# A chunked RWKV-7 scan on one core: the triangular inverse on 32-wide diagonal blocks in place of 64-wide heads

**Profile.** The page is one execution under the profiler, slowest core; times in us unless marked ns, Lnnn a source line. Parts: engine busy times, 40 slices in busy tenths (PEclk is TensorE's granted clock), DMA queues, the critical chain, the costliest instruction groups (busy, mean ns, idle before and its releaser), DMA issues. The chain is left out here.

```text
span 2908.7 us, 90329 instructions
## 1 busy us (share of the span) xinstructions
PE 2672.2 (92%) x39296; PEld 2128.5 (73%) x39296; DVE 1926.5 (66%) x3170; ACT 1408.9 (48%) x2125; POOL 297.7 (10%) x251
## 2 busy tenths in 40 slices
PE   5999988996999999997946999999999999999994
PEld 3455544665999999984526888888888888888882
DVE  4244147886555555634258888898888888899872
ACT  3211145774222222222224676667667667667753
POOL 0000000002211221113200010000000110000100
PEclk8999998997999999997977999999999999999997
DMA  3113125003212221125317999999999999999974
GB/s 124 40 43 124 55 101 213 1 1 80 55 48 55 76 55 48 47 84 187 117 58 281 328 320 322 330 338 321 323 331 328 320 326 321 324 346 321 318 263 161
DMA packets 283495, 547.81 MB, mean 188 GB/s; under 512 B 13376, under 2 KB 97088, under 8 KB 283168
## 3 DMA queue, kind: packets, MB, share of 16 engines
q1 hardware_dynamic: 274320, 508.63, 50.1%
q0 software_dynamic: 8848, 34.08, 4.5%
HBM read 490.24 MB, written 52.43 MB: 187 GB/s over the span
## 5 line engine op out<-in xcount | busy, mean ns | idle before, releaser
L1738 DVE SCALAR_TENSOR_TENSOR arena<-arena 128x1024 f16<-128x1024 f32 x768 | 898.2, 1219 | 49.6 <-ACT arena L1683 42.2
L1635 PE MATMUL ps<-arena 128*128 128x160 f16 x12288 | 857.4, 233 | 7.3 <-DVE arena L1773 4.2
L1635 PEld LDWEIGHTS ps<-arena 128*128 128x128 f16 x12288 | 853.8, 98 | 11.0 <-DVE arena L1773 4.6
L1683 ACT ACTIVATE arena<-arena 128x1024 f16<-128x1024 f32 x768 | 760.1, 1049 | 90.8 <-PE ps L1663 90.4
L879 PE MATMUL ps<-arena 64*64 64x32 f32 (+2 forms) x14080 | 500.9, 224 | 22.7 <-DVEq L1044 21.4
L879 PEld LDWEIGHTS ps<-arena 64*64 64x64 f32 x14080 | 481.7, 135 | 28.7 <-DVEq L1044 21.6
L1653 PE MATMUL ps<-arena 128*128 128x512 f16 x1536 | 342.6, 379 | 0.0
L387 PE MATMUL ps<-arena 128*128 128x512 f16 (+1 forms) x1584 | 285.7, 344 | 0.7 <-ACT arena L236 0.7
L1653 PEld LDWEIGHTS ps<-arena 128*128 128x128 f16 x1536 | 145.1, 98 | 176.9 <-DVE arena L1738 6.3
L387 PEld LDWEIGHTS ps<-arena 128*128 128x128 f16 x1584 | 154.9, 98 | 131.8 <-ACT arena L236 1.2
L1704 ACT ACTIVATE arena<-ps 128x160 f32<-128x160 f32 x256 | 77.8, 304 | 258.0 <-PE ps L1635 257.8
(11 more groups left out here) (227 smaller groups left out, 2770.2 us busy)
## 6 DMA issues: line engine op xcount, KB each, us to landing
arena<-w_gate SPq DMA_DIRECT2D x128, 1024.0 KB, 6.3
arena<-w_up SPq DMA_DIRECT2D x128, 1024.0 KB, 6.4
arena<-w_down SPq DMA_DIRECT2D x128, 1024.0 KB, 6.9
arena<-feat SPq DMA_DIRECT2D x120, 256.0 KB, 4.6
feat<-arena SPq DMA_DIRECT2D x20, 640.0 KB, 3.0
arena<-w_in SPq DMA_DIRECT2D x21, 512.0 KB, 3.9
arena<-tokens SPq DMA_DIRECT2D x20, 512.0 KB, 4.0
feat<-arena POOLq DMA_DIRECT2D x1, 7680.0 KB, 22.8
```

The costliest lines, as they stand in the source:

```text
L1635: ins = pe.matmul(ps[:, o:o + SLOTS], part(4 * c + 2 * w + k // 4, pw) [:, k % 4, f * P:(f + 1) * P], xT2[:, px, k], start=(k == 0 and i = ...
L1683: act.activation(split[k % SPLIT][:, q * PW:(q + 1) * PW], ring[k % RING][:, q * PW:(q + 1) * PW], ACT.Copy, scale=W_SCALE).then_inc(w_hi, 1)
L1738: v.scalar_tensor_tensor(split[k % SPLIT][:, WCH + q * PW:WCH + (q + 1) * PW], ring[k % RING][:, q * PW:(q + 1) * PW], W_SCALE, split[k % ...
```

**Timings so far.**

- median of 3 runs (lowest to highest): 2912.38 us (2907.59 to 2915.48)
- span of the profiled execution: 2908.7 us
- TensorE matmuls busy (share of the span): 2672.2 us (92%)
- TensorE weight loads busy: 2128.5 us (73%)
- VectorE busy: 1926.5 us (66%)
- ScalarE busy: 1408.9 us (48%)
- GpSimd busy: 297.7 us (10%)
- granted TensorE clock, mean (1 is full speed): 0.959

**Task.**

```python
def wkv7_scan(r, w, k, v, a, b, reverse):
    def step(S, inp):
        r_t, w_t, k_t, v_t, a_t, b_t = inp
        Sa = jnp.einsum('bhij,bhj->bhi', S, a_t)
        S = S * w_t[:, :, None, :] + Sa[..., None] * b_t[:, :, None, :] + v_t[..., None] * k_t[:, :, None, :]
        y = jnp.einsum('bhij,bhj->bhi', S, r_t)
        return S, y
    ...
    _, y = lax.scan(step, S0, (tm(r), tm(w), tm(k), tm(v), tm(a), tm(b)), reverse=reverse)
```

**Modification.** The levels are 1, 2, 4, 8, 16 in block size: the fp32 operands of the first five are kept as 32-wide diagonal blocks, four to a pair of heads, and each product is four matmuls on the diagonal 32x32 tiles of the array (`blocks`) in place of two on 64x64 tiles (`heads`). The moving columns of each halve. The last level joins two 32-wide blocks, by one 32x32 matmul a head and product. ScalarE copies the four diagonal 32x32 blocks of the pair products out of PSUM (`pair_diag`), VectorE copies the off-diagonal ones (`pair_off`) and the last level's result; GpSimd masks 32-wide operands, and copies the finished diagonal blocks into the 64-wide inverse that the state products read (`keep_diag`). The diff also uses two semaphores of an earlier stage again in the last stage of the kernel (not shown).

```diff
--- before.py
+++ after.py
-LEVELS = (1, 2, 4, 8, 16, 32)
+LEVELS = (1, 2, 4, 8, 16)
+HB = C // 2
+N_LVL = 2 * len(LEVELS) + 1
...
-        NL = len(LEVELS) - 1
+        WH = NI * HB
+        NL = len(LEVELS)
...
-        bm = [at(o2 + d * 2 * W, NI, 2, C) for d in range(2)]
-        o2 += 4 * W
+        bm = [at(o2 + d * W, NI, C) for d in range(2)]
+        o2 += 2 * W
         km = [at(o2 + d * 2 * W, NI, 2, C) for d in range(2)]
         o2 += 4 * W
-        inv = [at(o2 + d * W, NI, C) for d in range(2)]
-        o2 += 2 * W
         invT = [at(o2 + d * W, NI, C) for d in range(2)]
         o2 += 2 * W
-        prod_a = at(o2, 2 * (NL - 1), NI, C)
-        o2 += 2 * (NL - 1) * W
+        pair_diag = [at(o2 + d * WH, NI, HB) for d in range(2)]
+        o2 += 2 * WH
+        pair_off = [at(o2 + d * WH, NI, HB) for d in range(2)]
+        o2 += 2 * WH
+        inv = [at(o2 + d * WH, NI, HB) for d in range(2)]
+        o2 += 2 * WH
+        invT_diag = [at(o2 + d * WH, NI, HB) for d in range(2)]
+        o2 += 2 * WH
+        prods = at(o2, 2 * NL, NI, HB)
+        o2 += 2 * NL * WH
...
+        Q = [slice(HB * q, HB * q + HB) for q in range(4)]
+
+        def early(d, h):
+            return 2 * h + d
+
+        def late(d, h):
+            return 2 * h + 1 - d
...
+        def pair_block(d, q, s):
+            x = pair_banks(d, 0)[Q[q]].rearrange("p (a w b) -> p a w b", w=2, b=C)
+            return x[:, :, 0, s * HB:(s + 1) * HB]
...
+                def masked(g, d, levels):
+                    pool.wait_ge(diag_read[d], g + 1)
+                    for l in levels:
+                        pool.tensor_tensor(alv[d][:, l - 1], pair_diag[d],
+                                           lvl[:, NL * d + l:NL * d + l + 1, :].broadcast_to([P, NI, HB]),
+                                           ALU.mult).then_inc(lvl_masked[d], 1)
+
+                def keep_diag(g, d):
+                    pool.wait_ge(inv_ready[d], NL * g + NL)
+                    if g:
+                        pool.wait_ge(u_psum[d], 2 * g)
+                    for q in range(4):
+                        ins = pool.tensor_copy(invT[d][Q[q], :, q % 2 * HB:(q % 2 + 1) * HB], invT_diag[d][Q[q]])
+                    ins.then_inc(diag_kept[d], 1)
+
                 for g in range(NG):
-                    for levels in ((1,), range(2, NL + 1)):
+                    for levels in ((1,), range(2, NL)):
                         for d in range(2):
-                            pool.wait_ge(masks_ready[d], 3 * g + 2)
-                            for l in levels:
-                                pool.tensor_tensor(alv[d][:, l - 1], bm[d][:, :, 0],
-                                                   lvl[:, d, l:l + 1, :].broadcast_to([P, NI, C]),
-                                                   ALU.mult).then_inc(lvl_masked[d], 1)
+                            masked(g, d, levels)
+                    for d in range(2):
+                        keep_diag(g, d)
...
+                def blocks(out, lhsT, rhs):
+                    for q in Q:
+                        ins = pe.matmul(out[q], lhsT[q], rhs[q], start=True, stop=True)
+                    return ins
+
+                def blocks_turned(out, lhsT):
+                    for q in Q:
+                        ins = pe.matmul(out[q], lhsT[q], ident[q, q], start=True, stop=True)
...
-                        pe.wait_ge(masks_ready[d], 3 * g + 2)
+                        pe.wait_ge(masks_ready[d], 2 * g + 1)
                         for i in range(NI):
-                            ins = turned(at_bank(d, 0, i), invT[d][:, i])
+                            ins = blocks_turned(at_bank(d, 0, i, HB), invT_diag[d][:, i])
                         ins.then_inc(first_psum[d], 1)
                     for l in range(1, NL + 1):
                         for d in range(2):
                             pe.wait_ge(inv_ready[d], NL * g + l)
-                            pe.wait_ge(lvl_masked[d], NL * g + l)
+                            if l < NL:
+                                pe.wait_ge(lvl_masked[d], (NL - 1) * g + l)
                             for i in range(NI):
-                                ins = heads(packed(at_bank(d, 0, i, C // 2), l), alv[d][:, l - 1, i],
-                                            half_of(inv[d][:, i], l, d == 1))
+                                if l < NL:
+                                    ins = blocks(packed(at_bank(d, 0, i, HB // 2), l), alv[d][:, l - 1, i],
+                                                 half_of(inv[d][:, i], l, d == 1))
+                                else:
+                                    for h in range(2):
+                                        e, t = Q[early(d, h)], Q[late(d, h)]
+                                        ins = pe.matmul(at_bank(d, 0, i, HB)[t], pair_off[d][e, i], inv[d][e, i],
+                                                        start=True, stop=True)
                             ins.then_inc(ax_psum[d], 1)
...
                             for i in range(NI):
                                 x = prod(d, l)[:, i]
                                 if l < NL:
-                                    heads(packed(at_bank(d, 1, i, C // 2), l), invT[d][:, i], half_of(x, l, d == 1))
-                                ins = heads(packed(at_bank(d, 2, i, C // 2), l), x, half_of(invT[d][:, i], l, d == 0))
+                                    blocks(packed(at_bank(d, 1, i, HB // 2), l), invT_diag[d][:, i],
+                                           half_of(x, l, d == 1))
+                                    ins = blocks(packed(at_bank(d, 2, i, HB // 2), l), x,
+                                                 half_of(invT_diag[d][:, i], l, d == 0))
+                                else:
+                                    for h in range(2):
+                                        e, t = Q[early(d, h)], Q[late(d, h)]
+                                        ins = pe.matmul(at_bank(d, 2, i, HB)[e], x[t], invT_diag[d][t, i],
+                                                        start=True, stop=True)
                             ins.then_inc(xax_psum[d], 1)
...
+                                pe.wait_ge(diag_kept[d], g + 1)
...
                     for d in range(2):
+                        act.wait_ge(pairs_psum[d], 2 * g + 1)
+                        for q in range(4):
+                            ins = act.copy(pair_diag[d][Q[q]], pair_block(d, q, q % 2))
+                        ins.then_inc(diag_read[d], 1)
+                    for d in range(2):
                         act.wait_ge(first_psum[d], g + 1)
-                        act.copy(flat(inv[d]), bank(4 * d)).then_inc(inv_ready[d], 1)
+                        act.copy(flat(inv[d]), bank(4 * d, WH)).then_inc(inv_ready[d], 1)
                     for l in range(1, NL + 1):
                         for d in range(2):
                             act.wait_ge(ax_psum[d], NL * g + l)
-                            act.copy(half_of(flat(prod(d, l)), l, d == 1),
-                                     packed(bank(4 * d, W // 2), l)).then_inc(prod_ready[d], 1)
+                            if l < NL:
+                                ins = act.copy(half_of(flat(prod(d, l)), l, d == 1),
+                                               packed(bank(4 * d, WH // 2), l))
+                            else:
+                                ins = act.copy(flat(prod(d, l)), bank(4 * d, WH))
+                            ins.then_inc(prod_ready[d], 1)
...
+                def start_inverse(g, d):
+                    v.wait_ge(diag_read[d], g + 1)
+                    v.tensor_tensor(inv[d], pair_diag[d],
+                                    lvl[:, NL * d:NL * d + 1, :].broadcast_to([P, NI, HB]), ALU.mult)
+                    v.drain()
+                    v.tensor_tensor(invT_diag[d], inv[d],
+                                    lvl[:, 2 * NL:2 * NL + 1, :].broadcast_to([P, NI, HB]), ALU.add)
+
+                def read_pairs(g, d):
+                    v.tensor_tensor(bm[d], pair_banks(d, 0).rearrange("p (a w b) -> p a w b", w=2, b=C)[:, :, 1],
+                                    causal[:, d:d + 1, C:2 * C].broadcast_to([P, NI, C]), ALU.mult)
+                    for h in range(2):
+                        v.tensor_copy(pair_off[d][Q[early(d, h)]], pair_block(d, early(d, h), 1 - d))
+                    v.drain().then_inc(masks_ready[d], 1)
...
+                        start_inverse(g, d)
+                        read_pairs(g, d)
                     for d in range(2):
-                        mask_pairs(d, bm, 0)
-                    for d in range(2):
-                        v.wait_ge(pairs_psum[d], 2 * g + 2)
-                        mask_pairs(d, km, 2)
+                        mask_kt(g, d)
                     for l in range(1, NL + 1):
                         for d in range(2):
                             v.wait_ge(xax_psum[d], NL * g + l)
                             if l < NL:
```

(92 more changed lines are left out.)

**Effect.** Run time went up by 8.4%.

The changed kernel takes 3154.62 us (median of 4 runs, 3154.35 to 3155.9) against 2909.99 us before: a ratio of 1.084, 95% interval 1.0818 to 1.0861, or 245 us more. The forecast was 3106 us, in a range of 2890 to 3180.

What follows compares the result with a forecast made beforehand. TensorE was taken to bound the scan: 1,792 records at 27 ns less 960 at 30.2 ns add 19.4 us a step, 194 us over ten steps, to the kernel before, giving 3106 us, range 2890 to 3180.

Steps and rivals of the forecast that it cites:

- What bounds the scan: Scan: TensorE, busy 63.45 of 64 us, VectorE 35.13; smaller copies or adds gain nothing unless TensorE's stream gets shorter.
- The count: First transpose and levels 1 to 5, each of ten steps: 1,792 TensorE records in place of 960, 832 more.
- The price: TensorE's records in these products: 27 ns each, estimated below the 30.2 ns of before because 32 columns shorten the weight load.
- the prediction's rival: Level products: load alone sets 30 ns, four tiles overlap; 7.6 ns a record, stream 29.0 to 13.6 us, 2835 us; faster 0.25.
- The 3163 us: Whole kernel if the 832 added records cost 30.2 ns each: 25.1 us a step, 251 us in all.
- The new copies: New block copies, beside halved copies and adds of ScalarE, VectorE and GpSimd: hidden behind TensorE's 194 us; no separate size.

**Why the prediction was right, and which step of it failed.**

The main cause of the 245 us is the supply of instructions to TensorE. Each fp32 matmul is four instructions: the change adds 4,160 matmuls to a program written out in line, and the profile has 8,320 more records of matmuls and 8,320 more of weight loads, 16,640 of the 16,818 added instructions. They came in 65 more blocks of 256. TensorE worked off a block in a burst and waited for the next; the bursts start 3.5 to 4.1 us apart, and the span grew by 243.8 us, 3.75 us for each added block. Of these 243.8 us, 201 are idle time of TensorE (236.5 us before, 437.7 after). The proof is a pair of runs that execute the same matmuls, the level products a second time: written out in line they made the kernel 3636.9 us, run by a hardware loop 3281.8 us, with nearly the same busy time on the array (470.8 and 467.3 us for these products), a granted clock of 0.54 and 0.53 in stretches of these products (1000 to 1040 us in line, 1010 to 1060 us from the loop), and 118 fewer blocks fetched.

- **What bounds the scan.** The prediction said TensorE, so that smaller copies and adds of the other engines give nothing unless TensorE's stream gets shorter. That held before, with TensorE busy 63.45 of 64 us, and held after in a changed form: the stream of instructions to TensorE, not the array, which was busy 60.00 of 81.5 us. VectorE's busy time in the whole kernel went from 1926.5 to 1922.4 us and no gain came of it.
- **The count.** The prediction counted 832 more records in each of ten steps. The trace has 8,320 more. This carried the forecast.
- **The price, where the step failed.** The prediction read from the rows that no record goes below 30 ns and took this as a price of TensorE per record, then took off a little, to 27 ns, because a 32-column weight load is shorter. It is: the record of an fp32 load takes 192 ns at 128x128 (L1401 before), 135 ns at 64x64 (L879 before) and 104 ns at 32x32 (the burst at 988 us, full clock). The mechanism was wrong all the same. On the array a record of four 32x32 tiles is cheap: 128 of them took 1.26 us at full clock, 9.8 ns each at most. The small tile did nearly what the prediction's rival had it do (7.6 ns a record); but TensorE then waited for instructions, 170.5 us ahead of these products alone. Each record added cost 243.8 us / 8,320 = 29.3 ns, which is the 3.75 us of a block over its 128 records. The 3163 us that the prediction worked out at 30.2 ns and then put aside were nearer than its 3106.
- **Why the wrong reason gave nearly the right time.** The count was earned, the price was luck: two prices near 30 ns met. With the level products of the kernel before run twice from a loop, so that nearly nothing more was fetched, its 64x64 records still cost 29.5 ns each and the kernel took 3195.8 us: that was the tiles' own price. The supply's price, about 29 ns a record, is the next limit and lay hidden right behind it. Halving the tile removed the first and doubled the number of records under the second.
- **The strongest way to the other side.** The prediction's rival was a record price of 7.6 ns and a kernel of 2835 us. The price came near (9.8 ns at full clock); the time did not, since TensorE then stood waiting for its instructions.
- **The clock, which the prediction did not have.** The granted clock fell from 1.00 to a mean of 0.71 over a step, to 0.50 through a stretch of bursts and gaps (971.2 to 984.4 us), and the unchanged transposes of v, b and k went from about 62.6 us (three quarters of a group of 83.4 us) to 111.3 us busy; of the 243.8 us of longer span, 43 are busy time of TensorE. The lower clock does not make the wait: with the moving columns of the level products taken four times over, the clock of a step came up to 0.91 and these transposes down to 72.5 us, yet TensorE still stood idle 424 us of the kernel, waited 1.6 to 1.8 us between bursts where the clock was 1.00, and the kernel took 3142.6 us, 12 us less. How much the lower clock adds to the 245 us by itself is open, since that edit also gave the level products 51 us more of busy time.
- **The new copies.** The prediction let them hide behind TensorE. One is seen: the second direction's first transposes now wait for VectorE, 16.6 us over the kernel. No run took it away, so whether it lengthens the kernel or falls into the wait for instructions is open. What sets the 3.5 to 4.1 us between blocks (the latency of a fetch, or its rate) was not taken apart either.

**What to carry to other kernels.**

Count TensorE's instructions, not only its columns: four for an fp32 matmul here (16,640 for 4,160), and compare the array's time for 128 records with the 3.5 to 4.1 us that their block of 256 instructions took to come here. From these numbers (29.5 ns a record on the array with 64x64 tiles, 29.3 ns for each added record after the change) I would expect a smaller tile to pay only while the array is the slower of the two; that is an inference, no run shows one that paid. The signs of the other case were here idle time of TensorE put down to "issue" (170.5 us), bursts of 128 records, and the granted clock falling (1.00 to 0.71). Where they show, the way out is to fetch less (fewer and larger matmuls, or a loop whose body is executed more than once), not to make each matmul smaller. Of these, the runs tried the loop alone, on added work and with bodies of at most 256 instructions; the changed kernel itself was not mended by it.

**What the runs showed of the hardware that was not expected.**

- A hardware loop of two rounds around 128 or 256 instructions did not have to fetch them again: 17 more transfers, against 135 with the same work in line. The 160 loops left 69.8 us of idle time in all ahead of the level products, where the changed kernel has 170.5 us without loops. In one stretch 741 records, with two whole loops among them, followed each other without idle time (1049.29 us on, 10.91 us).
- A busy TensorE was not always granted the full clock. With the products from the loop it was busy 46.86 of 50 us and the granted clock of the stretch was 0.53; with 64 columns in place of 16 a matmul it was 0.91, at 61.60 of 80 us busy; with the 64x64 tiles of the kernel before, 1.00, at 63.45 of 64 us busy.
- fp32 products on four 32x32 tiles took 9.8 ns a record at full clock, a third of the 29.5 ns on two 64x64 tiles.
